# A decoder layer on eight cores: u groups interleaved, phase factors double-buffered, side steps spread, gates by tanh

**Profile.** One profiled execution on the slowest core, in us unless ns is written; L12 is line 12 of the kernel. 1 busy time (PEld: TensorE's weight loads), 2 busy tenths in 40 slices (PEclk: granted clock), 3 DMA queues, 4 the chain that ended last, 5 costly groups with the idle time before them and its releaser, 6 DMA issues.

```text
span 2548.6 us, 38150 instructions; the slowest of 8 cores (2522.9 to 2548.6 us)
## 1 busy us (share of the span) xinstructions
PE 2236.6 (88%) x14408; PEld 1239.2 (49%) x14408; DVE 848.9 (33%) x1398; ACT 549.0 (22%) x978; POOL 443.8 (17%) x368
## 2 busy tenths in 40 slices
PE   4796578877777776989999999999999999999998
PEld 2354344444444444555655445644654465446543
DVE  4552754544464143333222342111111111111133
ACT  5551231112121173333111122100110011001111
POOL 5674522444440000100000000000000000000000
PEclk9897788889898888999999999999999999999999
DMA  9647222322224843974834443323432344234431
GB/s 248 199 144 158 44 60 57 81 61 49 61 65 108 170 80 54 158 128 82 216 67 84 83 83 67 67 50 67 83 69 50 69 87 71 50 72 81 70 112 83
DMA packets 55873, 235.03 MB, mean 92 GB/s; under 512 B 8320, under 2 KB 22912, under 8 KB 33536
## 3 DMA queue, kind: packets, MB, share of 16 engines
q0 software_dynamic: 23616, 153.66, 34.2%
q1 hardware_dynamic: 30928, 72.65, 8.8%
q10 hardware_dynamic: 1152, 6.29, 0.6%
HBM read 359.68 MB, written 27.59 MB: 152 GB/s over the span
## 4 chain that ended last, share of the span: by engine, by line
PE 73%; DVE 12%; DMA 7%; issue 3%; ACT 3%; SPq 1%; POOL 1%; DVEq 0%; ACTq 0%; POOLq 0%
PE ps L743 68%; DVE arena L1384 7%; DMA arena<-tab_d 2%; DVE arena L1396 2%; DMA arena<-p_wo 2%; ACT arena L1096 1%; PE ps L802 1%; SPq L398 1%; PE ps L827 1%; DMA arena<-p_w 1%; DVE arena L1540 1%; POOL arena L568 1%; ACT L1096 1%; DVE ps L1384 1%; DMA arena<-p_v 1%
## 5 line engine op out<-in xcount | busy, mean ns | idle before, releaser
L743 PE MATMUL ps<-arena 128*128 128x432 bf16 (+4 forms) x11376 | 2061.3, 343 | 100.1 <-DVE arena L1384 36.1
L743 PEld LDWEIGHTS ps<-arena 128*128 128x128 bf16 x11376 | 1109.1, 99 | 1028.0 <-issue 170.9
L1384 DVE TENSOR_TENSOR arena<-arena,ps 128x512 f32<-128x512 f32 (+4 forms) x364 | 220.4, 606 | 879.3 <-PE ps L743 776.2
L1384 DVE TENSOR_TENSOR arena<-arena 128x432 bf16<-128x432 bf16 (+12 forms) x522 | 273.4, 524 | 504.1 <-ACT arena L1096 459.8
L568 POOL TENSOR_TENSOR arena<-arena 128x1152 f32<-128x1152 f32 (+4 forms) x136 | 267.0, 1963 | 247.9 <-PE ps L802 149.1
L1096 ACT ACTIVATE arena<-ps 128x432 bf16<-128x432 f32 (+3 forms) x216 | 104.3, 492 | 786.1 <-PE ps L743 786.1
L1096 ACT ACTIVATE arena<-ps,arena 128x432 f32<-128x432 f32 (+4 forms) x240 | 131.5, 560 | 570.3 <-PE ps L743 523.4
L557 POOL DMA_DIRECT2D arena<-p_w x64 | 33.8, 529 | 985.7 <-PE ps L743 857.1
L1096 ACT ACTIVATE arena<-arena 128x1 f32<-128x1 f32 (+8 forms) x150 | 124.6, 856 | 208.8 <-DVE arena L1384 157.6
L1396 DVE SCALAR_TENSOR_TENSOR arena<-arena 128x2048 bf16<-128x2048 f32 (+2 forms) x45 | 103.9, 2309 | 6.5 <-PE ps L743 1.6
L1099 ACT COPY arena<-ps 128x1024 bf16<-128x1024 bf16 (+7 forms) x132 | 72.7, 584 | 146.8 <-PE ps L743 111.1
(11 more groups left out here) (78 smaller groups left out, 513.6 us busy)
## 6 DMA issues: line engine op xcount, KB each, us to landing
arena<-p_w POOLq DMA_DIRECT2D x64, 1024.0 KB, 8.2
arena<-p_gate POOLq DMA_DIRECT2D x24, 1024.0 KB, 9.8
arena<-xm SPq DMA_DIRECT2D x18, 1024.0 KB, 13.9
y<-arena SPq DMA_DIRECT2D x9, 1024.0 KB, 3.9
arena<-xp SPq DMA_DIRECT2D x8, 1024.0 KB, 9.1
arena<-ck POOLq DMA_DIRECT2D x16, 512.0 KB, 13.2
arena<-cv POOLq DMA_DIRECT2D x16, 512.0 KB, 17.6
arena<-p_wo POOLq DMA_DIRECT2D x8, 1024.0 KB, 21.2
```

The lines of the kernel that those rows point to most:

```text
L743: inst = E.matmul(bank(b)[:, 0:n], lhs(kc), rhs(kc), start=kc == 0, stop=kc == KC - 1)
L1384: E.tensor_tensor(out, a, b, op).then_inc(s_dve, did('dve', *name))
```

**Timings so far.**

| | before |
|---|---|
| time, median of 3 runs | 2547.06 us (2544.8 to 2868.92) |
| the profiled execution: its own time, and the span of its slowest core | 2550.11 us, 2548.6 us |
| spans of the eight cores | 2522.9 to 2548.6 us |
| TensorE (PE) busy | 2236.6 us (88%), mean granted clock 0.947 |
| VectorE (DVE) busy | 848.9 us (33%) |
| ScalarE (ACT) busy | 549.0 us (22%) |
| GpSimd (POOL) busy | 443.8 us (17%) |
| ACT_TABLE_LOAD on ScalarE | 63 of 1283 ns, 80.8 us |
| chain that ended last, by engine | PE 73%, DVE 12%, DMA 7%, issue 3%, ACT 3% |

**Task.**

```python
xn = rmsnorm(x, norm1_g); z = xn @ w_in
u_pool, u_ssm, q = z[..., :1024], z[..., 1024:2048], z[..., 2048:3072]
gates = sigmoid(z[..., 3072:] + b_gate)                 # 3 gates of 2048 columns
y_pool = windows(u_pool) @ pool_w * pool_scale @ pool_proj
h_t = A_bar * h_(t-1) + B_bar u_t                       # complex diagonal state, 64 groups x 64
y = Re(C h) + D_skip * u_ssm
zg = gelu(y); zg = zg * sigmoid(zg @ glu_w + glu_b); y_ssm = zg @ ssm_proj
y_xa = softmax(q @ mem_k / 16) @ mem_v @ xa_wo          # 4 heads, 256 memory tokens
x = x + (gates[0]*y_pool + gates[1]*y_ssm + gates[2]*y_xa) @ w_out
x = x + square(relu(rmsnorm(x) @ mlp_w1)) @ mlp_w2      # then a final rmsnorm
```

**Modification.** Four things change. The last two token groups of u are computed in turn for each 128-column block (weights panel by panel), not one after the other, with the transposes and their norms placed a little earlier. The cosine and sine tables get two buffers, loaded at stage 3 of the chunk before; the decay stays single, loaded after stage 8; the sample states come chunk by chunk through memory. 54 side steps, not 48, lie beside the pool merge and 18, not 24, beside q, the key and value products being spread over q with another order of panels. The GLU gate and the SSM gate are taken as 1 + tanh(z/2), with the halves folded into the biases and one constant 0.25.

```diff
-T_AT = [{1: 4, 3: 5, 5: 6, 7: 7}, {1: 8, 3: 9, 5: 10, 7: 11}, {1: 12, 3: 13, 5: 14, 7: 15}, {1: 16, 3: 17, 5: 18}, {}]
+T_AT = [{1: 4, 3: 5, 5: 6, 7: 7}, {1: 8, 3: 9, 5: 10, 7: 11}, {0: 12, 1: 13, 3: 14, 5: 15, 7: 16}, {1: 17, 3: 18}, {}]
+U_ORDER = [(i, mc) for i in range(3) for mc in range(8)] + [(i, mc) for mc in range(8) for i in (3, 4)]
 TAB_AT = {(0, 1): 0, (0, 5): 1, (1, 1): 2, (1, 5): 3, (2, 1): 4, (2, 5): 5, (3, 1): 6, (3, 5): 7}
...
-        Tb = alloc('S', [3, 4, 128])
-        Rr, Ri, rhot = Tb[:, 0], Tb[:, 1], Tb[:, 2]
+        Rb = [alloc('S', [2, 4, 128]) for _ in range(2)]
+        rhot = alloc('S', [4, 128])
...
-        for nm, slot in (('q0', 'R0'), ('q1', 'R1'), ('q2', 'R2'), ('k0', 'R3'), ('k1', 'R0'), ('q3', 'R1'), ('v1', 'R3'), ('v0', 'R2'),
-                         ('k2', 'R0'), ('v2', 'R2'), ('v3', 'R3'), ('k3', 'R1')):
+        for nm, slot in (('q0', 'R0'), ('q1', 'R1'), ('q2', 'R2'), ('k0', 'R3'), ('k1', 'R0'), ('v0', 'R1'), ('v1', 'R3'), ('q3', 'R0'),
+                         ('k2', 'R2'), ('k3', 'R1'), ('v2', 'R3'), ('v3', 'R2')):
...
-        SM, SQ = 16, 64
-        K_AT = {4: (0,), 5: (1,), 7: (2, 3)}
-        V_AT = {6: 0, 7: 1}
+        beside_merge, beside_q = {}, {}
+        for p in range(48):
+            k = 16 + p + p // 8
+            beside_merge[divmod(p, 3)] = (k, k + 1) if p % 8 == 7 else (k,)
+        for t in range(24):
+            beside_q[divmod(t, 3)] = (70 + t // 4 * 3 + t % 4,) if t % 4 < 3 else ()
+        K_AT = {3: (0,), 4: (1,), 6: (2,), 7: (3,)}
+        V_AT = {5: 0, 7: 1}
...
+                if ch < 7 and j == 3:
+                    if ch > 0:
+                        E.wait_ge(s_dve, at('dve', 'Hprev', ch - 1))
+                        E.wait_ge(sem('o_hs'), at('o_hs', ch - 1))
+                    load_turns(ch + 1)
+                    load_h(ch + 1)
                 if ch < 7 and j == 9:
-                    E.wait_ge(s_dve, at('dve', 'Hprev', ch))
-                    load_tab(ch + 1)
+                    E.wait_ge(s_dve, at('dve', 'scan', ch))
+                    load_rho(ch + 1)
...
-                puts((2, 0, 1, 0, 1, 1, 2, 2)[mc])
+                puts((2, 0, 1, 0, 2, 1, 2, 1)[mc])
...
+                        if nm == 'pool' and len(beside_merge[(mc, gi)]) > 1:
+                            side(beside_merge[(mc, gi)][1])
...
-                fn(gsb[k % 2][:, 0:n], bank(bk(*src))[:, 0:n], ACT.Sigmoid, 'read', *src, bias=bias)
+                if nm in ('glu', 'ssm'):
+                    fn(gsb[k % 2][:, 0:n], bank(bk(*src))[:, 0:n], ACT.Tanh, 'read', *src, scale=0.5, bias=bias)
+                else:
+                    fn(gsb[k % 2][:, 0:n], bank(bk(*src))[:, 0:n], ACT.Sigmoid, 'read', *src, bias=bias)
...
+                        elif nm == 'ssm':
+                            stt(gtmp[:, 0:n], g, 1.0, p, ALU.add, ALU.mult, 'read', 'br', nm, mc, gi)
+                            C.name('dve', 'gs', nm, mc, gi)
+                            stt(merged[:, mc, t0:t0 + n], gtmp[:, 0:n], 0.25, merged[:, mc, t0:t0 + n], ALU.mult, ALU.add)
...
-                    tt(zg2[:, mc, t0:t0 + n], gsb[k][:, 0:n], zg[:, mc, t0:t0 + n], ALU.mult, 'zg2', mc, gi)
+                    stt(zg2[:, mc, t0:t0 + n], gsb[k][:, 0:n], 1.0, zg[:, mc, t0:t0 + n], ALU.add, ALU.mult, 'zg2', mc, gi)
```

More of the change, by code:

```diff
@@ L103, in emit @@
     zg_d = nc.dram_tensor('zg_d', [8, 128, NT], BF16, kind="Internal").ap()
+    h1_d = nc.dram_tensor('h1_d', [8, 128, 128], F32, kind="Internal").ap()
     mn_d = nc.dram_tensor('mn_d', [128, 4096], BF16, kind="Internal").ap()
@@ L242, in emit @@
         dg = alloc('S', [2, 128], BF16)
-        h1a = alloc('S', [8, 2, 4, 16])
-        h0b = alloc('S', [8, 2, 4, 16], BF16)
+        hso, h0s = [[alloc('S', [2, 4, 16]) for _ in range(2)] for _ in range(2)]
         s_a = top('S')
-        Tb = alloc('S', [3, 4, 128])
-        Rr, Ri, rhot = Tb[:, 0], Tb[:, 1], Tb[:, 2]
+        Rb = [alloc('S', [2, 4, 128]) for _ in range(2)]
+        rhot = alloc('S', [4, 128])
         St, Ht = alloc('S', [2, 4, 128]), alloc('S', [2, 4, 128])
@@ L269, in emit @@
         htb = alloc('S', [8, 4, 16])
+        h1a = alloc('S', [8, 2, 4, 16])
         back('S', s_z)
@@ L286, in emit @@
         back('S', s_c)
-        Vs = [alloc('S', [2, 1024], BF16) for _ in range(2)] + [KT.rearrange("p a b -> p (a b)").rearrange("p (a b) -> p a b", a=2)]
+        Vs = [alloc('S', [2, 1024], BF16), None] + [KT.rearrange("p a b -> p (a b)").rearrange("p (a b) -> p a b", a=2)]
         assert top('S') <= s_a
@@ L290, in emit @@
         zg = alloc('S', [8, NT], BF16)
+        Vs[1] = alloc('S', [2, 1024], BF16)
         assert top('S') <= s_b
@@ L320, in emit @@
         gated_panels('pool', 0, 'p_pp', R4)
-        for nm, slot in (('q0', 'R0'), ('q1', 'R1'), ('q2', 'R2'), ('k0', 'R3'), ('k1', 'R0'), ('q3', 'R1'), ('v1', 'R3'), ('v0', 'R2'),
-                         ('k2', 'R0'), ('v2', 'R2'), ('v3', 'R3'), ('k3', 'R1')):
+        for nm, slot in (('q0', 'R0'), ('q1', 'R1'), ('q2', 'R2'), ('k0', 'R3'), ('k1', 'R0'), ('v0', 'R1'), ('v1', 'R3'), ('q3', 'R0'),
+                         ('k2', 'R2'), ('k3', 'R1'), ('v2', 'R3'), ('v3', 'R2')):
             put((nm[0], int(nm[1])), 'p_' + nm[0], int(nm[1]), (slot,))
         for j in range(2):
-            put(('glu', j), 'p_glu', j, (('R0', 'R2')[j],))
-        R4 = ('R3', 'R1', 'R0', 'R2')
+            put(('glu', j), 'p_glu', j, (('R0', 'R1')[j],))
+        R4 = ('R3', 'R2', 'R0', 'R1')
         gated_panels('ssm', 1, 'p_sp', R4)
@@ L417, in load_um, with load_turns, load_rho, load_h @@
                 load('um%d' % (ch % 2), um[ch % 2], um_d[ch], ch)
-            def load_tab(ch):
+            def load_turns(ch):
                 E.wait_ge(sem('o_tab%d' % (ch % 2)), at('o_tab%d' % (ch % 2), ch))
-                load('tab', Tb.rearrange("p a b c -> p (a b c)"), tab_d[ch], ch)
+                load('turn%d' % (ch % 2), Rb[ch % 2].rearrange("p a b c -> p (a b c)"), tab_d[ch, :, 0:1024], ch)
+            def load_rho(ch):
+                load('rho', rhot.rearrange("p a b -> p (a b)"), tab_d[ch, :, 1024:1536], ch)
+            def load_h(ch):
+                load('h1_%d' % (ch % 2), hso[ch % 2].rearrange("p r g s -> p (r g s)"), h1_d[ch], ch)
+                load('h0_%d' % (ch % 2), h0s[ch % 2].rearrange("p r g s -> p (r g s)"), I['h0'][ch], ch)
             load_x(0)
@@ L442, in sp_program @@
             nx = 2 * NXB
-            for i in range(5):
+            for ui, (i, mc) in enumerate(U_ORDER):
                 c0, n = UG[i]
-                if i == 1:
+                if i == 1 and mc == 0:
                     load('gmem', gmem, bcast_row('mem_norm_g'))
-                if i == 4:
+                if i == 4 and mc == 4:
                     E.wait_ge(s_pe, at('pe', 'T', 18, 1))
@@ L451, in sp_program @@
                     pool_state(1)
[L452 to L463, removed]
+                e = 'act' if mc % 2 == 0 else 'dve'
+                E.wait_ge(S[e], at(e, 'read', 'u', i, mc))
+                dst = upre_d[mc, :, c0:c0 + n] if i < 2 else um_d[mc, :, c0:c0 + n]
+                E.dma_start(out=dst, in_=ust[ui % 8][:, 0:n]).then_inc(sem('o_u%d' % (ui % 8)), did('o_u%d' % (ui % 8), ui, by=16))
+                if nx < 19 and mc % 2 == 1:
+                    load_x(nx)
+                    nx += 1
+                if i == 4 and mc == 5:
+                    E.wait_ge(s_dve, at('dve', 'h1'))
+                    E.dma_start(out=h1_d.rearrange("c p n -> p c n"), in_=h1a.rearrange("p c r g s -> p c (r g s)")).then_inc(sem('o_h1'), did('o_h1', by=16))
+                    E.wait_ge(s_act, at('act', 'read', 'T', 18, 0))
+                    E.wait_ge(s_dve, at('dve', 'read', 'T', 18, 1))
+                    E.dma_start(out=mn_d, in_=mnT.rearrange("p a b -> p (a b)")).then_inc(sem('o_mn'), did('o_mn', by=16))
             def side(k):
@@ L489, in side @@
                     E.wait_ge(s_dve, at('dve', 'hs', ch))
-                    E.dma_start(out=O['hs'][ch], in_=h1a[:, ch].rearrange("p r g s -> p (r g s)")).then_inc(sem('o_hs'), did('o_hs', ch, by=16))
-            for mc in range(8):
-                E.wait_ge(sem('o_u%d' % mc), at('o_u%d' % mc, 4))
+                    E.dma_start(out=O['hs'][ch], in_=hso[ch % 2].rearrange("p r g s -> p (r g s)")).then_inc(sem('o_hs'), did('o_hs', ch, by=16))
+            for ui in range(32, 40):
+                E.wait_ge(sem('o_u%d' % (ui % 8)), at('o_u%d' % (ui % 8), ui))
             E.wait_ge(s_pe, at('pe', 'u', 4, 7))
-            load_tab(0)
+            load_turns(0)
+            load_rho(0)
+            E.wait_ge(sem('o_h1'), 16)
+            load_h(0)
             load('upre', upre, upre_d[0], 0)
@@ L509, in sp_program @@
                         sem('o_p%d' % (i % 2)), did('o_p%d' % (i % 2), 'st', i, by=16))
-            for k in range(SM, SQ):
-                side(k)
+            for mc in range(16):
+                for g in range(3):
+                    for k in beside_merge[(mc, g)]:
```

(102 more changed lines are left out.)

**Effect.** The kernel now needs 1.3% less time.

The changed kernel takes 2511.57 us (median of 4 runs, 2509.6 to 2516.67), beside 2547.86 us for the kernel before on the same chip. The ratio is 0.9865, with a 95% interval of 0.9844 to 0.9885: about 34.5 us faster (1.35%), just under half of the predicted 70.

A forecast was written before the change was run, and what follows sets the result against it. Before 1150 us TensorE waits on others and its granted clock falls; after that it is nearly always busy. Terms 45 + 20 + 12 - 7 = 70 us off 2547 gave 2477 us, between 2435 and 2512.

The forecast's parts named there:

- the phase factors: Scan chunks, output step: cosine and sine tables loaded a chunk ahead end VectorE's 39.9 us of waits; 45 us off with clock.
- the tables: ScalarE between 900 and 1000 us: tanh shares exp's table, so loads between gates and softmax go; 20 us off.
- the value panels: Attention value weights, holding the chain for 16.36 us: asked for earlier, with products spread; some 12 us off.
- the front: Before the pool merge: last phase table follows block 5, so GpSimd starts coefficients and pooling panels later; 7 us added.
- moving the side steps: Pool merge and q: six more side steps beside the merge fall away beside q, for nothing net.
- counter-case: Scan: VectorE's chain, not the transfer, sets chunk length; factors 20 us, tables and panels 20, about 2510 us; within 2%: 0.25.

**Why the prediction was wrong, and what of it was right.**

The forecast was 70 us off: 45 for the phase factors, 20 for the tables, 12 for the value panels, 7 back at the front, and nothing for moving the side steps. The chip gave about 34.5 us off, 1.35%. Put back or moved one at a time, the parts measure 29 (factors), 27 (tables) and 10 us (panels) gained, and 12 (last table) and 26 us (side steps) lost, each by roughly 7 us either way. That adds up to 28 of the 34.5, within the uncertainty of so many differences.

**Main cause of the outcome.** The gains of double-buffered factors (29 us), tanh gates (27 us) and earlier panels (10 us) were real, and 26 us of them were given back by the spread of the side steps. With both steps and panels as before the kernel ran at 0.9804 of the time before, with the panels alone as before at 0.9905; the spread is that difference, and it lies between the first output step and the first prompt score, 522.6 us against 496.2. Another 12 us went to the late last table.

**The step that failed** was the sentence that six more steps beside the pool merge fall away beside q, for nothing net. It counted TensorE's work, which indeed only moves. But a chunk of the scan goes back and forth between TensorE and VectorE, and beside the merge it took 65.7 us whether 8.9 or 10 units stood beside it. With fewer units per chunk TensorE waits instead: its output step waited 31.3 us in all in the changed kernel, 31.5 with the panels alone as before and 18.8 with steps and panels as before; between 356 and 693 us it was busy for 259.0, 259.4 and 278.8 us.

**The factors: right mechanism, term too large.** Predicted 45 us, the 39.9 us of VectorE's waits and a little clock; measured about 29. The single buffer put back raised the output step's wait from 31.3 to 60.8 us, as before the change (61.0), so about 30 us of that wait hung on the transfer and 31 do not. VectorE still turns the sums, scans and turns the states back, one operation after another, among the merges; in one chunk this ran from 600.0 to 625.4 us with a single break of 0.46 us, up to the start of the output step. Leaving out the products that turn the states back, about 4 us of VectorE's work in each of 8 chunks, brought 13 us, which shows that this work holds the chunks now, in part: some of what VectorE saved it then waited for TensorE's merge units. The forecast's own counter-case, that the scan's chain sets a chunk's length and the time ends near 2510 us, named the chain through VectorE and very nearly the time. The closeness is luck, for its split was wrong: it gave the factors 20 us, not 29, tables and panels together 20, not 37, and the loss in the steps it did not have.

**The front: right, and too small.** The forecast said that the last table would follow a later block and bring the pooling panels 7 us later; the first of them landed 13.5 us later. GpSimd had the table at 182.3 us, but ScalarE, in program order, reached it at 195.6 us, behind the copies of the blocks and transposes ahead of it; before the change it came at 183.4 us, 2.5 us after the table was ready. With the table alone moved from block 5 to block 2, 12 us came back (8.0 by the spans of the two profiled executions), with the interleaving in place. So the place of the table cost most of that time. The first output step then still started 6.4 us later than before the change (345.5 us against 339.1); what part of that is the interleaving's own is not shown.

**The tables: right, slightly too small.** Predicted 20 us, measured 27 with sigmoid put back, which takes the table loads from 21 to 63 again. That is net of VectorE's longer gate operations, which were not priced apart, and 8 of the 27 us lie in a stretch whose table loads did not change.

**The panels: right, within the uncertainty of 7 us.** Predicted 12 us, measured 10, although their transfer still stood on the chain for 14.0 us (16.4 before). TensorE's own wait for the value panels was 3.6 us in the changed kernel and 8.6 with the panels as before.

**What to carry to other kernels.**

Where a serial loop between two engines is threaded through units of other work, measure how long one turn takes. Here it took 65.7 us with 8.9 units beside it and with 10, so putting more of the loop beside fewer units saved nothing and added waits: divide the time of a turn by that of a unit before moving steps. When blocks are reordered, look at every job that hangs on a block number, such as the last phase table: an engine that works in program order comes to it late even if its input is ready, and whoever waits for it pays. Price a removed transfer by the wait of the engine that sets the time, with and without it (60.8 and 31.3 us here), not by the wait of the engine that used the data plus a margin.

**What the hardware showed.**

The same three products of the output step took 0.88 us after waits of 3.4 us and more in the changed kernel and 0.53 us where TensorE had waited 1.4 us or less; in the kernel with the old steps one of them still took 0.53 us after a wait of 3.51 us, so the wait alone doesn't decide it. In the 50 us around such a wait the granted clock was 0.83, a mixture of the two levels. So the same step can cost more when waits precede it, 0.35 us more in these three products, and a wait can cost more than its length. The Trainium skill, page "TensorE: Matmul & The Clock Gate", section "HAM oscillation — how this bites in real kernels", describes a kernel that goes back to the slow clock at each recurring wait; the rows here agree in kind, with waits for VectorE where the page has waits for transfers.

Less expected was how easily ScalarE's table loads can be priced wrong: 42 of them, 53.9 us of its time at 1283 ns each, were worth 27 us to the kernel, half their busy time. That the rest ran while TensorE had other work is likely and was not traced load by load.
